# The first transfers of a hybrid decoder layer: weights in full rows behind two row groups of activations, and warm-up products paced by GpSimd

### What is the reference?

```python
h = rmsnorm(x, g_mix)
u, q, k, v, gl = jnp.split(h @ w_in, SPLITS, axis=-1)
a = pool_mix(u, pool_prefix, pos0, w_pool_grp, pool_scale)
o = attend(q, k, v, sinks)                  # sliding window of 128, 8 heads, 2 key heads
ga, gb = jnp.split(jax.nn.sigmoid(gl), 2, axis=-1)
x = x + (ga * (a @ w_branch_pool) + gb * (o @ w_branch_attn)) @ w_out
up = rmsnorm(x, g_ffn) @ w_up               # 1024 -> 2 * 2816
gate, val = jnp.split(causal_conv3(up) + conv_b, 2, axis=-1)
x = x + (silu(gate) * val) @ w_down
y = rmsnorm(x, g_final)
```

### What does the change do?

The first weights are read by one transfer in place of four. The activations are read by three transfers of 2, 3 and 3 row groups, and the first weights stand second, behind the first two row groups. Three products of ones run in place of eight, and they wait until GpSimd has cleared `hn` (1104 columns) six times, each time waiting for the one before; `hn` is written with its real values only later.

```diff
-WARM = 8
+TICKS, WARM = 6, 3
+
+X_PARTS = [slice(0, 2), slice(2, 5), slice(5, KD)]
...
-            for n in range(4):
-                sp.dma_start(xT[:, 2 * n:2 * n + 2, :], x[:, 2 * n:2 * n + 2, :]).then_inc(x_in[n], 16)
-                sp.dma_start(ring[:, 0, 4 * n:4 * n + 4, :], first[:, 4 * n:4 * n + 4, :]).then_inc(w_first[n], 16)
+            for n, part in enumerate(X_PARTS):
+                sp.dma_start(xT[:, part, :], x[:, part, :]).then_inc(x_in[n], 16)
+                if n == 0:
+                    sp.dma_start(ring[:, 0, :, :], first).then_inc(w_first, 16)
...
                 if pair == 0:
-                    if n % 4 == 0:
-                        pe.wait_ge(w_first[n // 4], 16)
+                    if n == 0:
+                        pe.wait_ge(w_first, 16)
...
             pe.wait_ge(ones_done, 1)
+            pe.wait_ge(paced, TICKS)
             for n in range(WARM):
                 pe.matmul(PS[:, SCORES, 0:P], ones[:, :], ones[:, :], start=True, stop=True)
...
             link(pool.memset(qx[:, :], 0.0))
+            for n in range(TICKS):
+                pool.memset(hn[:, :, :], 0.0).then_inc(paced, 1)
+                pool.wait_ge(paced, n + 1)
```

More of the change, by code:

```diff
@@ L193, in sem @@
             return ctx.enter_context(nc.semaphore(name))
-        x_in = [sem(f"x_in{n}") for n in range(4)]
-        w_first = [sem(f"w_first{n}") for n in range(4)]
+        x_in = [sem(f"x_in{n}") for n in range(len(X_PARTS))]
+        w_first = sem("w_first")
         w_in = [sem(f"w_in{n}") for n in range(RING)]
@@ L228, in hybrid_layer @@
         pool_step = sem("pool_step")
+        paced = sem("paced")
         block = ctx.enter_context(nc.Block())
@@ L496, in _ @@
                 rows = slice(2 * n, 2 * n + 2)
-                a.wait_ge(x_in[n], 16)
+                for i, part in enumerate(X_PARTS):
+                    if part.start <= rows.stop - 1 < part.stop:
+                        a.wait_ge(x_in[i], 16)
                 a.activation(sqx[:, rows, :], xT[:, rows, :], ACT.Square).then_inc(x_sq, 1)
@@ L588, in _ @@
             for k in range(KD):
-                if k % 2 == 0:
-                    dve.wait_ge(x_in[k // 2], 16)
+                for i, part in enumerate(X_PARTS):
+                    if k == part.start:
+                        dve.wait_ge(x_in[i], 16)
                 dve.tensor_scalar(xg[:, k, :], xT[:, k, :], vec[:, V_GMIX + k:V_GMIX + k + 1], None, ALU.mult)\
```

### What did one profiled run look like?

How to read it: one execution, slowest core, us unless ns; L and a number is a source line. 1 busy time by engine, 2 the same in 40 slices (tenths; PEclk the granted TensorE clock), 3 DMA queues, 4 the chain that set the end, 5 groups by cost and what they waited for, 6 DMA issues and landing times.

```text
span 238.3 us, 4400 instructions; the slowest of 8 cores (235.5 to 238.3 us)
## 1 busy us (share of the span) xinstructions
PE 224.4 (94%) x1818; PEld 218.7 (92%) x1818; DVE 88.4 (37%) x304; ACT 56.0 (23%) x136; POOL 30.8 (13%) x74
## 2 busy tenths in 40 slices
PE   6667999999999999999999999999999999999990
PEld 5556989999979999999999999999999999999980
DVE  1420639905120343112464554646556461000013
ACT  3230203710001000223542332424233251000010
POOL 0000540781000000442000000000000022111110
PEclk9799999999999999999999999999999999999996
DMA  6999999999999999999999999988988870000002
GB/s 128 245 307 322 311 269 299 331 321 308 332 337 318 326 337 345 330 340 330 329 329 340 322 340 298 297 285 272 309 250 285 269 268 0 3 0 3 0 0 95
DMA packets 10675, 60.34 MB, mean 253 GB/s; under 512 B 1504, under 2 KB 2416, under 8 KB 3872
## 3 DMA queue, kind: packets, MB, share of 16 engines
q1 hardware_dynamic: 10080, 58.92, 77.6%
q0 software_dynamic: 288, 0.84, 0.9%
q10 hardware_dynamic: 288, 0.31, 0.4%
HBM read 58.66 MB, written 1.40 MB: 252 GB/s over the span
## 4 chain that ended last, share of the span: by engine, by line
PE 84%; DMA 6%; DVE 3%; ACT 3%; SPq 2%; issue 0%; DVEq 0%
PE PS L329 63%; PE PS L482 17%; DMA ring<-weights 6%; ACT prob L520 2%; SPq L270 1%; PE PS L378 1%; PE PS L432 1%; PE PS L405 1%; SPq L269 1%; ACT L526 1%; DVE big L647 0%; DVE prob L640 0%; DVE yg L768 0%; PE PS L417 0%; PE PS L490 0%
## 5 line engine op out<-in xcount | busy, mean ns | idle before, releaser
L329 PE MATMUL PS<-h2g,ring 128*128 128x138 f32 x704 | 83.4, 280 | 0.0
L329 PEld LDWEIGHTS PS<-h2g,ring 128*128 128x128 f32 x704 | 83.2, 189 | 0.0
L482 PE MATMUL PS<-act,ring 128*128 128x136 f32 x352 | 40.9, 279 | 0.0
L482 PEld LDWEIGHTS PS<-act,ring 128*128 128x128 f32 x352 | 40.8, 190 | 0.0
L543 ACT ACTIVATE conv<-ext,vec 128x138 f32<-128x138 f32 x44 | 19.7, 495 | 52.1 <-DVE ext L725 52.1
L329 PEld LDWEIGHTS PS<-hn,ring 128*128 128x128 f32 x256 | 30.6, 189 | 1.3 <-issue 0.8
L329 PE MATMUL PS<-hn,ring 128*128 128x138 f32 x256 | 31.5, 281 | 0.2 <-ACT gates L526 0.2
L737 DVE SCALAR_TENSOR_TENSOR conv<-ext,vec,conv 128x138 f32<-128x138 f32 x88 | 27.8, 358 | 0.8
L329 PE MATMUL PS<-xg,ring 128*128 128x138 f32 (+1 forms) x128 | 17.0, 288 | 1.6 <-DMA ring<-weights 1.6
L724 DVE TENSOR_TENSOR ext<-PS,inv 128x138 f32<-128x138 f32 x22 | 6.6, 302 | 32.0 <-PE PS L329 32.0
L329 PEld LDWEIGHTS PS<-xg,ring 128*128 128x128 f32 x128 | 16.2, 189 | 2.5 <-DMA ring<-weights 2.1
(11 more groups left out here) (136 smaller groups left out, 177.7 us busy)
## 6 DMA issues: line engine op xcount, KB each, us to landing
ring<-weights SPq DMA_DIRECT2D x53, 1024.0 KB, 17.8
xT<-x SPq DMA_DIRECT2D x4, 266.0 KB, 7.1
ring<-weights SPq DMA_DIRECT2D x4, 256.0 KB, 7.8
u<-uext POOLq DMA_DIRECT2D x1, 336.0 KB, 8.5
table<-tables SPq DMA_DIRECT2D x1, 297.0 KB, 15.8
wgrp<-pool_w SPq DMA_DIRECT2D x1, 256.0 KB, 18.2
y<-yg SPq DMA_DIRECT2D x1, 192.0 KB, 1.9
y<-yg ACTq DMA_DIRECT2D x1, 192.0 KB, 2.2
```

Source lines behind the costliest of these rows:

```text
L329: ins = pe.matmul(out, w, row(n), start=n == 0, stop=n == count - 1)
L482: ins = pe.matmul(acc(f"down{m}")[:, 0:TOKENS], w, act[:, k, :], start=k == 0, stop=k == NFF - 1)
```

### How fast was the old version?

| what | before |
|---|---|
| time, three runs | 238.56, 240.53, 240.95 us (median 240.53) |
| profiled execution | 240.13 us, span of its slowest core (6) 238.3 us |
| spans of cores 0 to 7 | 235.9, 235.9, 236.9, 236.8, 235.5, 236.7, 238.3, 235.8 us |
| TensorE busy, core 6 | 224.4 us (94%) |
| first gate product (`hn,ring`) on cores 3, 4, 5, 6 | 38.6, 37.6, 38.8, 40.2 us |
| core 3, 12 to 15 us | 8 matmul instructions, granted clock 0.51 |
| core 3, 15 to 18 us | 15 matmul instructions, granted clock 1.00 |
| transfers of a ring slot, 1 MB each, issued after the first pair | 53 |

### What did the forecast say?

TensorE's stream was taken as the bound, so its start sets the end. The stage ending 2 to 2.8 us before core 6's, less a straggler's share, gave 1.7 us: 238.8 us, 236.5 to 241.2 in 8 cases of 10.

### Did it help?

Run time went down by 0.51%.

| | before | after |
|---|---|---|
| median of 22 runs | 241.06 us | 238.52 us |
| ratio, of the executions within 1.5% of the fastest of their kernel | 1 | 0.9949 (95%: 0.993 to 0.9968) |
| profiled execution | 240.13 us | 239.38 us |
| spans of cores 0 to 7 in it | 235.5 to 238.3 us | 236.6, 235.4, 235.2, 235.5, 236.0, 235.9, 235.4, 237.3 us |
| first query product, cores 0 to 7 | 18.3, 17.4, 19.2, 19.2, 17.9, 18.4, 20.7, 17.5 us | 19.3, 18.0, 17.7, 18.1, 18.3, 18.5, 18.1, 20.0 us |

By the ratio the kernel is half a per cent faster, 1.2 us. The medians lie 2.5 us apart, as six executions of before at 242.0 to 243.2 us count there and not in the ratio.

The account below looks back on a forecast made before the run.

Parts of the forecast that it names:

- A late start is kept to the end: Gate products: core 4 starts at 37.6 us, core 6 at 40.2; their spans, 235.5 and 238.3 us, differ by about as much.
- The waits of the slowest core mostly go: Core 6, key and value stage and query start: its waits for weights at 16.99 and 20.66 us, 3.5 us, mostly vanish.
- The first weights at 7.5 to 8 us, all activations at 10 to 11: Opening transfers: the first weights were expected whole at 7.5 to 8 us and all activations at 10 to 11 us.
- The sum: Stage before the queries: start at 8.6 us, 4 to 6 us at 0.88 us a product, then 0.45; end 17.8 to 18.7.
- 4 to 6 us of real products at half the clock: After three cold early products, the first 4 to 6 us of real products run at half clock, 0.88 us each.
- The typical core gains nothing, a straggler gives part back: Stage ends as on an ordinary core now, 2 to 2.8 us before core 6's; another late core leaves 1.7 us.
- The size: Whole kernel: a gain of 1.7 us, to 238.8 us; faster by over 1% had a chance of 0.37.

### Why the prediction came out right, and which of its steps did not

The main cause: the first weights in one transfer of full rows no longer come in late pieces, and no core falls behind. Before, 39 of 336 core spans were over 237.5 us; after, none of 174, and with the new transfers alone, the eight early products left as they were, none of 62. In the traces of those two kernels no core waits for weights once its first product has started. The slowest of eight cores, which makes the time, came down from 237.85 to 236.47 us in the mean, while the median core stayed (235.7 and 235.8 us). The kernel went to 0.9949 of its time, 238.52 us in the median.

- **A late start is kept to the end.** Right. From the first gate product to the end of the span it is 197.9 to 198.1 us, before (37.6 to 235.5 on core 4, 40.2 to 238.3 on core 6) and after (37.1 to 235.2 on core 2, 39.4 to 237.3 on core 7).
- **The waits of the slowest core mostly go.** Right. It waited 1.89 us before its last key and value products and 1.64 us before its queries. After the change no core waits for weights once its first product has started. With only the pacing of the early products changed, the old transfers still held one core until 20.7 us, by waits of 0.86 and 1.55 us. These two are the only late cores that a trace with the old transfers shows; for the other late spans the same cause is inferred.
- **The first weights at 7.5 to 8 us, all activations at 10 to 11.** Wrong. The first real product starts at 9.0 to 9.9 us, the second part of the activations is there at 11.8 to 12.3 us and the last at 13.2 to 13.5. The sum had the stage begin at 8.6 us. The pacing has a share in this: the three products let go by the six memsets (which end at 7.5 us) keep TensorE until 9.0 us, and with the eight early products of before and the new transfers the first real product started at 8.4 to 9.4 us.
- **4 to 6 us of real products at half the clock.** Right in kind, too long for most cores. From the first real product to the first at full pace it took 1.8 to 6.2 us, under 4 us on five cores of eight; until then a new product began about every 0.88 us (slow products below), then every 0.45. The late landing and the shorter slow stretch cancelled: the queries were forecast at 17.8 to 18.7 us and start at 17.7 to 18.5 on six cores. That this sum came out is luck in part.
- **The typical core gains nothing, a straggler gives part back.** Right. The mean start of the queries went from 18.6 to 18.5 us, and one core still started at 20.0, now by slow products that last until 15.9 us. With 27 early products that run until the weights are there, no core starts later than 18.0; the kernel then takes 0.9919 of the time of the kernel before.
- **The size.** 1.7 us was forecast; 1.2 us is what the ratio gives, and 2.5 us the medians.

The three paced products are worth next to nothing here, taken together: they begin at 7.6 us at the pace of 1.2 GHz, and slow products stand behind them as behind the eight that ended at 4.8 us. There are fewer, 4.0 of over 0.8 us a core against 5.3, but the first starts half a microsecond later, and the queries start at 18.5 and 18.6 us. The Trainium skill, TensorE: Matmul & The Clock Gate, "What's actually happening", says that "the default state is throttled, and activity releases the throttle". The traces agree: 27 early products, with no gap of over 0.4 us until the weights came, left no slow product behind them.

Why it takes full rows: with the first weights in the same place in the queue, but in four transfers of 2 KB rows, the first product started at 10.2 us in the mean in place of 9.4, more slow products followed, 47 of 82 core spans were over 237.5 us, and the ratio was 1.0023 (0.9977 to 1.0068). The Trainium skill, DMA: Bandwidth & Descriptors, "Bandwidth", has the rule "Batch DMAs to ≥1 MiB for ≥75% of peak", measured there on transfers that GpSimd issues; the four transfers of 256 KB against the one of 1 MB, issued by SyncE here, agree in direction. Whether row length, the number of transfers or the one wait for all four counts was not tried.

Open: how the gain divides. The transfers alone took 238.93 and 239.33 us in the only two executions in which all eight cores can be compared, about 0.8 and 0.4 us less than the kernel before beside them. The pacing alone left one of 48 core spans late, where the rate of before would give five or six; that it takes a part of the late cores away is not excluded. An estimate from the spans on record: the slowest of eight drawn at random averages 237.8 us for the kernel before, 236.8 for the transfers alone, 236.8 for the pacing alone (with 48 spans uncertain by some 0.6 us) and 236.5 for the whole change. Nor was it tried what it does alone that the second pair is issued at 2.6 us in place of 5.1, as fewer transfers stand ahead of it, or shown why a piece came as late as 17 us.

### What carries over to other kernels?

When eight cores do the same work and the slowest makes the time, look at the spread of one stage over the cores before its mean: here the mean start did not move, and the gain lay in the few late cores; the two of them that were traced had been held by a late piece. Where a whole stage needs the data, try one transfer of full rows. Here early products were worth their place only when they ran until the data was there: three at 7.6 us or eight until 4.8 left 1.6 us more on the latest core than 27 with hardly a gap.

### What did the runs show of the hardware that was not expected?

- Of two neighbouring cores (0 and 1, 2 and 3, and so on) one was early when the other was late with the old transfers: beside a core of over 237.5 us the other of its pair took 235.1 us in the mean (39 cases of the kernel before), while the cores of the other pairs in the same executions took 236.0 us. Over 168 pairs the spans of two neighbours have a correlation of -0.36; for cores of different pairs it is 0.01. That would fit if the two drew on something in common, but this was not shown.
- The clock column can read 1.00 where products run at the pace of 1.2 GHz: core 7 after began 8 instructions from 12 to 15 us, core 2 began 15, and both rows read 1.00. The instructions' own times are the surer sign.
- Pace and start do not fix when the clock rises: behind the same three products, all at 7.6 us, and a first real product at 9.3 and 9.8 us, core 2 was fast from 11.2 us and core 7 from 15.9.
